# A four-layer model block: reordered statistics, casts and convolutions in the input stages

## The diff under test

In layers 1 and 2, TensorE does the four gathers of the SWA heads ahead of input tile 10 instead of behind it, and starts SWA ahead of the six MLA query tiles instead of behind the second. ScalarE and VectorE follow: the copy of the first SWA head stands ahead of the squares of the MLA queries, and `head_stat` stands between the two evacuations of `up`. In layers 3 and 4, the high half of the scaled memory rows is written by VectorE (`tsc`) instead of ScalarE. In layer 3 the four convolutions stand behind the evacuations 4, 5, 6 and 7 instead of 5, 7, 9 and 11.

```diff
@@ TensorE, in_a
-                s = chunk()
-                done(tile(claim(10), s, 0, KT, h_rows), 10)
                 pe.wait_ge(free[4], bk.emptied(4, -1))
                 for i in range(4):
                     gathered(0, i, slice(0, P), 4, 4 + i, i == 0, i == 3)
+                s = chunk()
+                done(tile(claim(10), s, 0, KT, h_rows), 10)
...
+                bk.close(EARLY_IN)
+                start(SWA)
                 s = chunk()
-                bk.close(EARLY_IN)
                 for i in range(MLA_HEADS):
-                    if i == 2:
-                        start(SWA)
                     done(tile(claim(18 + i), s, 2 * i, 2, lambda k, half: cqn[:, k, half, :]), 18 + i)
@@ ScalarE, in_a
+                prep(SWA, 0)
                 for i in range(MLA_HEADS):
-                    if i == 2:
-                        prep(SWA, 0)
                     tt = 18 + i
                     sc.wait_ge(ready[tt % 4], bk.filled(tt % 4, tt // 4))
                     square(11 + i, slice(0, 96), ps[tt % 4][0:96, :])
@@ ScalarE, mem_squares
                     fn(sq[:, k % 2, 0:M_MEM], memx[:, k, :], ACT.Square).then_inc(square_ready, 1)
-                    fn(memh[:, k, 0, :], memx[:, k, :], ACT.Copy, scale=col(f"mem{j}", k)).then_inc(h_hi_ready, 1)
                     mr.n += 1
@@ VectorE, in_a
                 evac(1, 2, up[:, 0, :])
+                head_stat(4, 0, T, 0)
                 evac(2, 2, up[:, 1, :])
                 dve.sem_inc(up_ready, 1)
-                head_stat(4, 0, T, 0)
@@ VectorE, mem_row
                 tt(ssq[:, 0:M_MEM], ssq[:, 0:M_MEM], sq[:, k % 2, 0:M_MEM], ALU.add)
-                dve.wait_ge(h_hi_ready, hhi.up())
+                tsc(memh[:, k, 0, :], memx[:, k, :], col(c, k))
@@ VectorE, in_r
                     if i < KT:
                         mem_row(j, i)
-                    if i >= 5 and i % 2:
-                        conv((i - 5) // 2)
+                    if 4 <= i < 8:
+                        conv(i - 4)
```

More of the change, by code:

```diff
@@ L1454, in in_a, with mem_squares @@
                 bk.close(USES_IN_A)
-            def mem_squares(j):
+            def mem_squares():
                 sc.wait_ge(ld_mem, 16 * mem_loads[0])
@@ L1470, in in_r @@
                 stat(6, 0, full, TB, 1.0 / D)
-                mem_squares(0)
+                mem_squares()
                 sc.wait_ge(mem_ready, mr.at())
@@ L1519, in in_f @@
                 fn(fa[0:16, :], fe[0:16, :], ACT.Ln, bias=col("one")[0:16]).then_inc(fl_ready, 1)
-                mem_squares(1)
+                mem_squares()
                 sc.wait_ge(mem_ready, mr.at())
```

## The computation

```python
def first_block(...):                       # layers 1, 2
    h = rms_norm(x, attn_norm[l]); proj = h @ w_in[l]
    q_a, k_a, v_a, u_b, cq_c, ckv_c, kr_c = split(proj)
    out_a = swa_mixer(rms_norm(q_a), rms_norm(k_a), v_a, ...)
    out_b = pool_mixer(u_b, ...)
    out_c = mla_mixer(...)                  # q = rms_norm(c_q) @ w_qb; kv = rms_norm(c_kv) @ w_kvb
    ...
def rglru_group(h, ...):                    # layer 3
    u, gate, xq = split(h @ w_in)
    u = causal_conv4(u, conv_w) + conv_b
    r, i = sigmoid(blocks(u) @ w_r + b_r), sigmoid(blocks(u) @ w_i + b_i)
    ...
def memory_group(xq, mem, g_mem, w_kv, ...):   # layers 3, 4
    k, v = split(rms_norm_2(mem, g_mem) @ w_kv)
    q, k = rms_norm_2(heads(xq)), rms_norm_2(heads(k))
    ...
```

## The kernel as it stood

| | before |
|---|---|
| time, median of 3 | 2532.64 us (2532.01 to 2532.96) |
| profiled execution, its own time | 2532.64 us |
| its span in the trace | 2530.8 us |
| TensorE (PE) busy | 2378.3 us, 94% |
| VectorE (DVE) busy | 1113.7 us, 44% |
| ScalarE (ACT) busy | 495.5 us, 20% |
| GpSimd (POOL) busy | 1685.3 us, 67% |
| mean granted TensorE clock | 0.972 |

### Profiler output for the unedited kernel

One profiled execution on the slowest core, in us unless ns is written; L12 is line 12 of the kernel. 1 busy time (PEld: TensorE's weight loads), 2 busy tenths in 40 slices (PEclk: granted clock), 3 DMA queues, 4 the chain that ended last, 5 costly groups with the idle time before them and its releaser, 6 DMA issues.

```text
span 2530.8 us, 29132 instructions
## 1 busy us (share of the span) xinstructions
PE 2378.3 (94%) x10786; PEld 1915.5 (76%) x10786; DVE 1113.7 (44%) x1306; ACT 495.5 (20%) x926; POOL 1685.3 (67%) x1370
## 2 busy tenths in 40 slices
PE   5978999999997899999999799999999898999999
PEld 4766788888766678888887568888877675888887
DVE  7674543322367444332248645215344443550440
ACT  3245111110124511111011511001111163110000
POOL 5465677777746567777776668767775554776774
PEclk9988999999998899999999899999999999999999
DMA  4300122222320012222232122222222200222222
GB/s 143 113 17 17 61 89 99 99 83 93 114 98 24 17 67 85 98 99 85 92 122 100 39 79 83 100 100 100 98 102 84 84 17 17 95 95 96 97 100 83
DMA packets 37840, 207.88 MB, mean 82 GB/s; under 512 B 3532, under 2 KB 10316, under 8 KB 16888
## 3 DMA queue, kind: packets, MB, share of 16 engines
q1 hardware_dynamic: 37752, 206.70, 23.5%
HBM read 204.55 MB, written 2.13 MB: 82 GB/s over the span
## 4 chain that ended last, share of the span: by engine, by line
PE 59%; DVE 4%; POOL 2%; ACT 2%; issue 1%; DVEq 0%; POOLq 0%; ACTq 0%
PE ps L822 18%; PE ps L827 18%; PE ps L826 18%; POOL wl L650 1%; PE ps L1184 1%; PE ps L895 1%; PE ps L1158 1%; ACT rt L1334 1%; DVE nt L1702 0%; DVE t L1710 0%; DVE nt L1710 0%; POOL wh L644 0%; POOL act L722 0%; PE ps L1159 0%; PE ps L1160 0%
## 5 line engine op out<-in xcount | busy, mean ns | idle before, releaser
L650 POOL TENSOR_TENSOR wl<-raw,wh 128x512 fp32r<-128x512 f32 (+1 forms) x776 | 1049.3, 1384 | 0.0
L644 POOL TENSOR_SCALAR wh<-raw 128x1024 fp32r<-128x1024 f32 (+1 forms) x388 | 430.7, 1130 | 597.1 <-PE ps L822 469.9
L822 PE MATMUL ps<-h,wh 128*128 128x512 f32 x1576 | 617.3, 392 | 21.8 <-POOL wl L650 9.2
L827 PE MATMUL ps<-h,wl 128*128 128x512 f32 x1576 | 613.9, 390 | 0.0
L826 PE MATMUL ps<-h,wh 128*128 128x512 f32 x1576 | 613.8, 389 | 0.0
L822 PE MATMUL ps<-act,wh 128*128 128x512 f32 x1120 | 437.9, 391 | 3.1 <-POOL act L722 2.1
L826 PE MATMUL ps<-act,wh 128*128 128x512 f32 x1120 | 436.3, 390 | 0.0
L827 PE MATMUL ps<-act,wl 128*128 128x512 f32 x1120 | 436.2, 389 | 0.0
L822 PEld LDWEIGHTS ps<-h,wh 128*128 128x128 f32 x1576 | 296.2, 188 | 91.3 <-issue 26.3
L826 PEld LDWEIGHTS ps<-h,wh 128*128 128x128 f32 x1576 | 296.2, 188 | 62.0 <-issue 1.0
L827 PEld LDWEIGHTS ps<-h,wl 128*128 128x128 f32 x1576 | 296.1, 188 | 61.8
(11 more groups left out here) (339 smaller groups left out, 2824.9 us busy)
## 6 DMA issues: line engine op xcount, KB each, us to landing
raw<-w_gu SPq DMA_DIRECT2D x44, 1024.0 KB, 4.8
raw<-w_up SPq DMA_DIRECT2D x32, 1024.0 KB, 4.8
raw<-w_down_b SPq DMA_DIRECT2D x32, 1024.0 KB, 4.9
raw<-w_down_a SPq DMA_DIRECT2D x32, 704.0 KB, 4.0
raw<-w_in_a SPq DMA_DIRECT2D x14, 1024.0 KB, 4.9
raw<-w_in_f SPq DMA_DIRECT2D x13, 1024.0 KB, 4.9
raw<-w_in_r SPq DMA_DIRECT2D x11, 1024.0 KB, 4.9
raw<-w_out_a SPq DMA_DIRECT2D x8, 1024.0 KB, 7.7
```

Source lines behind the costliest of these rows:

```text
L644: pool.tensor_scalar(hi_s[:, part], raw[s][:, part], 1.0, 1.0, ALU.mult, ALU.mult).then_inc(hi_done, 1)
L650: ins = pool.tensor_tensor(lo_s[:, part], raw[s][:, part], hi_s[:, part].bitcast(F32), ALU.subtract)
L822: first = pe.matmul(out, w_hi, v_hi, start=start, stop=False)
L827: return pe.matmul(out, w_lo, v_hi, start=False, stop=stop)
```

## A guess before measuring

The prediction took TensorE to bound almost the whole kernel. Its terms, -5.4 (layers 1 and 2), +7 (layer 3) and +0.5 (layer 4), made +2.1 us; with 1 us for a lower clock, 2535.8 us, range 2527 to 2543.

## Measured

New time over old: 1.0064, so slower.

The changed kernel takes 2549.77 us (median of 4 runs, 2547.52 to 2551.61) against 2532.8 us before: ratio 1.0064, 95% interval 1.0051 to 1.0077; it is slower by 17 us by the two medians, by 16 by the ratio. The profiled execution took 2546.21 us, with a span of 2544.4 us against 2530.8: its trace holds 13.6 us of the loss.

The account below looks back on a forecast made before the run.

Parts of the forecast that it names:

- Layers 1 and 2 give 2.7 us each: Input blocks of layers 1 and 2: head statistics and early start fill VectorE's idle time, taking 2.7 us per layer off.
- forecast gain of 5.4 us: Layers 1 and 2 together: 5.4 us off the path, 2.7 us in each.
- the 1.3 that were forecast: Layers 1 and 2: ScalarE's first query square stands behind its own copy of the queries, giving back about 1.3 us.
- Layer 3 costs 7 us: Layer 3 input block: the chain of memory statistics starts about 8 us later, and 7 us of it stay.
- 4.1 us for the order: Layer 3: the last convolution, 4.1 us on VectorE, goes ahead of the last two query evacuations.
- 5 for the casts: Layer 3: VectorE gets eight more 256-wide casts, put at 0.6 us each, 5 us.
- a lower clock behind the new stall: Added to the sum of the layers: 1 us for a lower clock behind the new stall.
- Layer 4 costs 0.5 us: Layer 4: VectorE waits for TensorE between evacuations, so its added casts cost about 0.5 us.
- The strongest opposite case: Layer 3's casts cost only 2 us beside idle GpSimd, first layers give 5 each: 2525 us; faster had chance 0.26.

## Review

### Why the kernel lost 17 us where 3 were forecast

The forecast was 2535.8 us, range 2527 to 2543; measured were 2549.77 us, 17 us over the kernel before instead of 3. Of the loss, 11 us lie in layer 3 and 5.3 in layers 1 and 2. Of the 14 us by which the forecast missed, 10.7 lie in layers 1 and 2, where 5.4 us less were forecast, and the rest in layer 3.

**The main cause.** In layer 3, four convolutions on VectorE stand directly behind the evacuations of tiles 4 to 7, together with eight casts that VectorE took over from ScalarE. There VectorE was full before. With both, the evacuations of tiles 4 and 7 start 33.5 us apart (1334.71 and 1368.22), while TensorE needs 5.44 us per tile (before the change, with nothing else to do, VectorE emptied two `up` tiles 5.44 us apart, each as soon as TensorE had it ready), 16.3 us for three:

```profile
731.56 0.69 DVE L1702 TENSOR_TENSOR up<-ps,rstd 128x512 f32<-128x512 f32 x1 [2.92 <-PE ps L827]
737.00 0.69 DVE L1702 TENSOR_TENSOR up<-ps,rstd 128x512 f32<-128x512 f32 x1 [4.75 <-PE ps L827]
```

The four banks run out: TensorE waits 1.0 and 5.4 us for a bank. Behind the second wait the last input tile took 8.4 us instead of 5.44, at a granted clock of 0.66, and the chain of memory statistics that follows starts 9.8 us late. With the convolutions alone put back the kernel took 2538.63 us, 11 us less than with the whole change; between the norm sums in front of and behind the layer's attention part lay 219.8 us instead of 229.8 (219.7 before). With the casts alone put back it took 2544.44 us, 5 us less, with 224.4 us between the norm sums.

**Layers 1 and 2 give 2.7 us each: wrong, in its sign.** The forecast counted on the idle time of VectorE ahead of the first attention query, 3.97 us, and on TensorE's wait for the score banks, and that wait did fall, from 5.03 to 2.64 us. The step that failed is that it treated the move of `head_stat` (the reciprocal roots of the heads) as free. It stands now ahead of the evacuation of bank 2, and TensorE needs bank 2 for the latent tiles: a new wait of 3.65 us in each layer, more than the gain. The changes in these layers alone took 5.3 us more than the kernel before; with `head_stat` behind the evacuations, and the rest of them kept, 3 us less (2531.45 against 2534.42, at the edge of its interval). So the forecast gain of 5.4 us was there in part, and the place of one call, 7 us in two layers, turned it round. The gain itself was too large by a second, smaller term. In that last kernel VectorE's idle time of 3.97 us is gone, but ahead of the first query evacuation it waits 2.60 us for ScalarE's square, where it had waited 0.21: 2.4 us given back per layer, not the 1.3 that were forecast. That leaves 1.6 us per layer, an estimate from these waits. In the changed kernel as it is, the idle time was not even filled: it was 4.69 us.

**Why that wait is 3.65 us.** By the durations of the trace before, in which `head_stat` ran beside an idle GpSimd in 4.4 us, the evacuation would have come in time. In its new place it ran beside a split of weights by GpSimd, and took 8.6 us: its four middle operations, all on SBUF, took 1.37 to 1.67 us instead of 0.41 to 0.68. The moved gathers had a part in this: in layer 2 they put 3.7 us between two input tiles, and the split started by as much later (it ran from 731.87 to 738.90 before, from 735.61 to 744.14 after), so that it covered all of the statistics but the last operation. With that split cut to 8 columns per piece, the statistics took 4.4 us and the wait was gone.

**Layer 3 costs 7 us: right in its mechanism, too small.** The late evacuations, the gathers behind them and the dependent chain that keeps the delay were forecast, with the chain 8 us late, though its two terms, 4.1 us for the order and 5 for the casts, make 9.1. It was 9.8 us late, and all of it stayed: 10.1 us. The mis-sized term is this sum of two separate delays, with TensorE never short of a bank. The eight casts of layer 3 did take about 5.7 us. But the order alone cost 4.7 us, the casts alone 0.1 us, and both 10.1, of which 6.5 us are waits of TensorE for a bank and 3.0 the last input tile at the low clock. For a lower clock behind the new stall the forecast had added 1 us. The casts alone were nearly free for two reasons. The accumulating steps of the four convolutions happened to take 10.9 us instead of 15.6, so that the statistics started only 2.1 us late. And of 1.7 us that were left of this ahead of the gate tiles, 1.5 were given back in them, where TensorE had the full clock that it had not had before. The windows view of those tiles, before and then with the casts alone in layer 3 (the granted clock, as a share of 2.4 GHz, stands behind the five engines):

```profile
1398.00:1402.00 4.00, 3.35 (x8) 2.71 (x9) 2.03 (x2) 2.08 (x4) 1.79 (x2) 0.57 0.31 59
```

```profile
1403.00:1407.00 4.00, 1.87 (x8) 1.59 (x9) 3.64 (x3) 3.34 (x6) 3.44 (x3) 1.00 0.00 0
```

0.57 is mostly the lower level of 1.2 GHz, after a stand of 4.1 us; 1.00 is 2.4 GHz, after a stand of 3.3 us. With the order alone changed in layer 3, a stand of 3.4 us was followed by 0.87 and then 0.50, so the length of the stand does not decide it. That the casts alone were free is thus a matter of phase, and not a property of theirs; which of the two reasons weighs more was not tried.

**Layer 4 costs 0.5 us:** it was 0.1 in the changed kernel's trace. In two others with the same casts (`head_stat` put back behind the evacuations, and GpSimd's split cut short) the layer's attention part took 313.5 us instead of 311.4, with a granted clock of 0.91 instead of 1.00 from 20 to 40 us into it; whether the casts have a part in that is open.

**The range.** It allowed for shorter casts and a larger gain in layers 1 and 2, but not for two errors in the same direction: +5 instead of -5 us in these layers, and about 3 us more in layer 3. The strongest opposite case, a faster kernel, rested on the same unpriced move.

What stays open: how much each layer keeps. The 3.65 us wait is in both layers 1 and 2 in every trace with `head_stat` moved and GpSimd's split whole, but in the profiled run of the changed kernel, itself 3.6 us under the median, layer 1 had won it back by the end of its attention (249.16 us before, 248.99 after at the same matmul), while with layers 1 and 2 changed alone the same matmul stood at 252.06. The granted clock is low at different places in these traces (from 190 to 200 us it is 0.66 before, 0.52 in the changed kernel and 0.67 with layers 1 and 2 alone; from 210 to 220 it is 0.79, 0.96 and 0.81); what moves it was not tried.

### What to carry to other kernels

When a statistic or any long chain of small operations is moved ahead of an evacuation, ask first who waits for that PSUM bank, and price the chain by what the other engines do at its new place, not at its old one. When work is moved to an engine that is full for a stretch, sum its work between two evacuations against TensorE's time per tile and count banks: two small additions that are each harmless can together use up the slack, so they are to be tried alone and together. An early start is worth having only for the part that the next wait does not depend on.

### What the runs showed of the hardware

VectorE's operations lengthened beside GpSimd by kind. In the changed kernel, while GpSimd split a chunk, `TENSOR_SCALAR` from SBUF took 1.37 to 1.39 us instead of 0.41, and `SCALAR_TENSOR_TENSOR` with two SBUF operands 1.66 us instead of 0.68. The one that read PSUM kept its 0.68 us, and evacuations from PSUM kept 0.69 us throughout. The GpSimd side of it, after the change, layer 2:

```profile
735.61 2.07 POOL L644 TENSOR_SCALAR wh<-raw 128x1024 fp32r<-128x1024 f32 x2 [11.34 <-issue]
737.63 6.51 POOL L650 TENSOR_TENSOR wl<-raw,wh 128x512 fp32r<-128x512 f32 x4
```

Four GpSimd operations in 6.51 us, 1.63 us each, and VectorE's operations in the same stretch follow one another at 1.4 to 1.7 us: one for one. GpSimd lengthened too: before, with `head_stat` behind it and not beside it, the same four took 5.00 us. As soon as the split ended (744.14) the next VectorE operation took 0.68 us. The Trainium skill, page "SBUF — State Buffer", section "SBUF: two separate sides", says that VectorE and GpSimd share a pair of ports under an exclusive lock that is held for a whole instruction, and that only VectorE operations with two SBUF inputs or in a two-port mode take part. By that rule, the trace agrees, as far as it goes (no view shows whether the `TENSOR_SCALAR` operations, with one SBUF input, ran in a two-port mode): the PSUM readers kept their time, the others took that of the GpSimd operation beside them, and with GpSimd's operations cut to 8 columns the chain fell from 8.6 to 4.4 us.

The cost of such a neighbour was thus nearly a doubling of a dependent chain, and it varied with what ran beside it: the same three accumulating steps of a convolution took from 2.32 to 5.05 us within one stage of one run.
